# Expert results kept in tile order in DRAM: whole-tile stores, and gathers where rows are combined

**Trace summary.** How to read it: one execution, slowest core, us unless ns; L and a number is a source line. 1 busy time by engine, 2 the same in 40 slices (tenths; PEclk the granted TensorE clock), 3 DMA queues, 4 the chain that set the end, 5 groups by cost and what they waited for, 6 DMA issues and landing times.

```text
span 2603.6 us, 31103 instructions
## 1 busy us (share of the span) xinstructions
PE 2415.6 (93%) x12273; PEld 1860.2 (71%) x12273; DVE 1725.7 (66%) x2990; ACT 985.7 (38%) x1265; POOL 407.8 (16%) x292
## 2 busy tenths in 40 slices
PE   6999999688978999999899999989999999999997
PEld 4666776333344445777689999989999878777775
DVE  4635343543325566666428989899996678888886
ACT  4645441222113113773323343346554333333332
POOL 0000000111000000000000011133441334444530
PEclk9999999789999999999999999999999999999998
DMA  5235442799970102101223576689898899999992
GB/s 204 98 129 194 162 162 76 292 417 415 408 309 33 65 1 97 66 33 65 81 97 127 186 241 234 225 297 356 339 344 314 322 340 385 380 381 380 382 370 87
DMA packets 157694, 591.82 MB, mean 227 GB/s; under 512 B 15495, under 2 KB 81223, under 8 KB 124648
## 3 DMA queue, kind: packets, MB, share of 16 engines
q1 hardware_dynamic: 91168, 384.06, 39.2%
q0 software_dynamic: 41472, 142.63, 14.7%
q10 hardware_dynamic: 24904, 63.09, 6.3%
HBM read 535.20 MB, written 62.91 MB: 230 GB/s over the span
## 4 chain that ended last, share of the span: by engine, by line
PE 52%; DVE 24%; issue 10%; DMA 8%; ACT 4%; POOL 1%; ACTq 0%; DVEq 0%; POOLq 0%
DVE window L611 6%; PE P L2770 4%; PE P L2772 4%; PE P L2771 4%; DVE part L611 4%; PE P L2593 3%; PE P L2385 3%; DVE ug L1472 3%; DVE tmp L619 3%; DMA W<-in_w_up 2%; PE P L2181 2%; PE P L2182 2%; PE P L2183 2%; PE P L2446 2%; ACT part L2034 2%
## 5 line engine op out<-in xcount | busy, mean ns | idle before, releaser
L611 DVE TENSOR_TENSOR part<-raw,part 128x2048 fp32r<-128x2048 f32 x136 | 311.0, 2287 | 169.8 <-ACT part L2034 166.8
L2770 PE MATMUL P<-hr,part 128*128 128x384 f32 (+1 forms) x1136 | 397.2, 350 | 19.0 <-DVE part L611 18.3
L2771 PE MATMUL P<-hr,part 128*128 128x384 f32 (+1 forms) x1136 | 391.4, 345 | 0.0
L2772 PE MATMUL P<-hr,part 128*128 128x384 f32 (+1 forms) x1136 | 391.2, 344 | 0.0
L2893 POOL DMA_INDIRECT ug<-in_ur,sparse x128 | 178.6, 1396 | 1184.6 <-DVE window L1364 721.9
L2874 PE MATMUL P<-part,ge 128*128 128x512 f32 x768 | 302.5, 394 | 12.2 <-DVE part L611 11.5
L2875 PE MATMUL P<-part,ge 128*128 128x512 f32 x768 | 299.6, 390 | 0.0
L2876 PE MATMUL P<-part,ge 128*128 128x512 f32 x768 | 299.6, 390 | 0.0
L2034 ACT ACTIVATE part<-raw 128x2048 fp32r<-128x2048 f32 x136 | 260.6, 1916 | 102.9 <-PE P L2876 82.3
L2770 PEld LDWEIGHTS P<-hr,part 128*128 128x128 f32 x1136 | 214.4, 189 | 30.4 <-DVE part L611 24.6
L2771 PEld LDWEIGHTS P<-hr,part 128*128 128x128 f32 x1136 | 214.6, 189 | 4.9
(11 more groups left out here) (391 smaller groups left out, 4343.1 us busy)
## 6 DMA issues: line engine op xcount, KB each, us to landing
raw<-in_u SPq DMA_DIRECT2D x64, 1024.0 KB
raw<-in_vd SPq DMA_DIRECT2D x64, 1024.0 KB
W<-in_w_up SPq DMA_DIRECT2D x25, 2048.0 KB, 18.1
W<-in_w_in SPq DMA_DIRECT2D x18, 2048.0 KB, 8.6
W<-in_w_down SPq DMA_DIRECT2D x13, 2048.0 KB, 14.0
W<-in_ada_w SPq DMA_DIRECT2D x12, 2048.0 KB, 7.8
a_scratch<-gt ACTq DMA_DIRECT2D x128, 192.0 KB
w_scratch<-window ACTq DMA_DIRECT2D x12, 2048.0 KB, 12.7
```

Of the source, the lines that this page charges most:

```text
L611: return v.tensor_tensor(out=out_, in0=in0, in1=in1, op=op)
L2770: t.matmul(b, wh[:, k, js], HR[0][:, k, lo:S], start=k == 0, stop=False)
L2771: t.matmul(b, wh[:, k, js], HR[1][:, k, lo:S], start=False, stop=False)
L2772: ins = t.matmul(b, wl[:, k, js], HR[0][:, k, lo:S], start=False, stop=k == 7)
```

**Old kernel.**

- time, median of 3: 2602.18 us (2598.29 to 2605.34)
- the profiled execution: 2605.34 us, its span 2603.6 us
- PE / DVE / ACT / POOL busy: 93% / 66% / 38% / 16%
- DMA read / written over the span: 535.20 MB / 62.91 MB
- a 2 MiB load of gate and up weights, issue to landing: 18.1 us
- one indirect DMA of GpSimd in a later stage (`ug<-in_ur`), mean on POOL: 1396 ns

**Reference program.**

```python
def hierarchical_moe(h, w_rg, b_rg, w_re, b_re, w_gate, w_up, w_down):
    # top-1 of 4 groups, then top-2 of the 8 experts in that group
    ...
    combine = (jax.nn.one_hot(g_idx[:, 0], N_GROUPS, dtype=jnp.float32)[:, :, None]
               * within[:, None, :] * g_w[:, :, None]).astype(h.dtype)
    y = jnp.zeros_like(h)
    for g in range(N_GROUPS):
        sl = slice(g * EXPERTS_PER_GROUP, (g + 1) * EXPERTS_PER_GROUP)
        act = jax.nn.silu(jnp.einsum('nd,edf->nef', h, w_gate[sl])) * jnp.einsum('nd,edf->nef', h, w_up[sl])
        act = act * combine[:, g, :, None]
        y = y + jnp.einsum('nef,efd->nd', act, w_down[sl])
    return y
# x = x + y, and on to the second block
```

**Change tried.**

- Results stay in tile order: `y_rows` has 31 x 128 rows, and each tile is stored whole by a plain transfer from ScalarE's queue once both halves are evacuated. `ROW` and the arithmetic that made it are gone.
- Empty places get list entry 0, so every gather reads 128 rows, without bounds check.
- The position of each pair, tile * 128 + place, is kept in `PU`; the eight loads before the combination are gathers by `PU` from GpSimd.
- The 15 overflow tiles of `y_rows` are filled by GpSimd early in the program (after the twelfth projection, `pj_mm` 12) with finite values from the constants.
- In the loops of PE and DVE, `tile_in(i + 2)` comes ahead of the turn of the activations of tile i instead of behind it.
- The load into slot 5 no longer waits for the first gather.

```diff
--- before.py
+++ after.py
@@ -94,7 +94,7 @@
             return ctx.enter_context(nc.semaphore(name))
 
         s = {n: sem("s_" + n) for n in (
-            "const par z_v x0 x1 x2 x3 nsq nmm nv nw h_v pj_mm pj_a hn_v cv sc_a ada_v ada_mm ada_a att_mm att_a att_v "
+            "const par z_v zd x0 x1 x2 x3 nsq nmm nv nw h_v pj_mm pj_a hn_v cv sc_a ada_v ada_mm ada_a att_mm att_a att_v "
             "mg_mm mg_v op_mm op_v wr rt_mm rt_v rt_a ht_mm ht_a hd mi_mm mi_a mi_v mu_mm mu_a mu_v mt_mm mm_v md_mm md_a md_v "
             "gx0 gx1 gx2 ys0 ys1 ys2 cx lay rope ly_mm ly_v ly_a xg xw xp xa xv xy gy0 gy1 gy2 gy3 cb_mm cb_v "
             "kv_mm kk_a hm_a kp_mm ro_mm ro_v w4_key fl_mm fl_v fl_a hp_mm hp_a hp_v tt_mm tt_a sp_mm sp_a sp_v iv_mm iv_v "
@@ -151,7 +151,7 @@
         Wd = nc.dram_tensor("w_scratch", [12, 128, 128 * 32], f32).ap()
         Hd = nc.dram_tensor("h_rows", [S, D], f32).ap()
         Ad = nc.dram_tensor("a_scratch", [32, 128, 4 * 384], f32).ap()
-        Yd = nc.dram_tensor("y_rows", [2 * S, D], f32).ap()
+        Yd = nc.dram_tensor("y_rows", [128 * NT, D], f32).ap()
 
         def reg(at, n):
             assert at + n <= NA
@@ -206,11 +206,10 @@
         LGT = small(512)
         NE, OVF, CUM, CU2 = (small(32) for _ in range(4))
         AA, SL, TL, IX = (small4(32) for _ in range(4))
-        PF = small(16)
-        LST, ROW = (kept[:, lo:lo + 32].bitcast(u32)[:, 0:NT] for lo in (16, 64))
-        TIF = small(8)
+        PF, PU = small(24), kept[:, 8:16].bitcast(u32)
+        LST = kept[:, 16:48].bitcast(u32)[:, 0:NT]
+        TIF = small(4)
         EI = small(NX_ * 32).rearrange("p (o n) -> p o n", o=NX_)
-        EF2, EF3 = (small(32)[:, 0:NT] for _ in range(2))
         EF, EU = small(16), kept[:, 48:64].bitcast(u32)
         assert base[0] <= 8 * S
         HT = tiles(8, 8).rearrange("p (q c) n -> p q (c n)", q=4)
@@ -777,11 +776,6 @@
 
             dve.wait_ge(s["wr"], 32)
             rt(tt(WR, WR, par("gf1").unsqueeze(2).broadcast_to([128, 8, 36]), MUL), "wrg")
-            rt(v.tensor_copy(TIF[:, 4:8], TID[:, :]))
-            rt_wait()
-            rt(ts(TIF[:, 0:4], TIF[:, 4:8], 1.0, None, ADD))
-            rt_wait()
-            rt(ts(TIF[:, 4:8], TIF[:, 4:8], 1.0 + S, None, ADD))
             for x in (("ga", 6), ("ga", 7), ("w", 5)):
                 low_part(x)
             for c in range(8):
@@ -885,10 +879,16 @@
             rt_wait()
             rt(v.tensor_reduce(out=PF[:, 0:16], in_=LGT.rearrange("p (n e) -> p n e", e=32), axis=AX.X, op=ADD))
             rt_wait()
+            rt(stt(PF[:, 16:24], PF[:, 8:16], 128.0, PF[:, 0:8], MUL, ADD))
+            dve.wait_ge(s["wr"], 32)
+            rt(v.tensor_copy(TIF, TID[:, :]))
+            rt_wait()
+            rt(v.tensor_copy(PU, PF[:, 16:24]), "pu")
             rt(tt(OS, iota.unsqueeze(1).broadcast_to([128, 8, 128]), PF[:, 0:8].unsqueeze(2).broadcast_to([128, 8, 128]), EQ_))
             rt(tt(OT[:, :, 0:NT], iota[:, 0:NT].unsqueeze(1).broadcast_to([128, 8, NT]), PF[:, 8:16].unsqueeze(2).broadcast_to([128, 8, NT]), EQ_))
             rt_wait()
-            rt(tt(OT[:, :, 0:NT], OT[:, :, 0:NT], TIF.unsqueeze(2).broadcast_to([128, 8, NT]), MUL), "lists")
+            rt(tt(OT[:, :, 0:NT].rearrange("p (k q) n -> p k q n", k=2), OT[:, :, 0:NT].rearrange("p (k q) n -> p k q n", k=2),
+                  TIF.unsqueeze(1).unsqueeze(3).broadcast_to([128, 2, 4, NT]), MUL), "lists")
             rt(tt(EI, CUM.unsqueeze(1).broadcast_to([128, NX_, 32]), iota[:, 0:NX_].unsqueeze(2).broadcast_to([128, NX_, 32]), ALU.is_le))
             rt(v.tensor_copy(NX[:, 0:1], CUM[:, 31:32]), "nx")
             rt_wait()
@@ -898,15 +898,7 @@
             rt_wait()
             rt(v.tensor_copy(EU[:, 0:NX_], EF[:, 0:NX_]), "ei")
             dve.wait_ge(s["rt_mm"], 4)
-            rt(ts(EF2, bank[6][:, 0:NT], 0.5, 4096.0, ALU.is_lt, MUL))
-            rt_wait()
-            rt(ts(EF3, bank[6][:, 0:NT], S + 0.5, -float(S), GT_, MUL))
-            rt(stt(EF2, bank[6][:, 0:NT], -1.0, EF2, ADD, ADD))
-            rt_wait()
-            rt(tt(EF3, EF3, EF2, ADD))
-            rt(v.tensor_copy(ROW, EF2))
-            rt_wait()
-            rt(v.tensor_copy(LST, EF3), "lst")
+            rt(v.tensor_copy(LST, bank[6][:, 0:NT]), "lst")
             dve.wait_ge(s["rt_a"], 4)
             rt(v.reciprocal(SM[:, :, 1:2], SM[:, :, 0:1]))
             dve.wait_ge(s["rt_a"], 5)
@@ -1025,11 +1017,11 @@
             tile_in(1)
             tile_up(0)
             for i in range(NP):
+                if i + 2 < NP:
+                    tile_in(i + 2)
                 dve.wait_ge(s["mt_mm"], i + 1)
                 dve.wait_ge(s["md_mm"], 2 * i - 2)
                 v.tensor_copy(AV[i % 2], k2(bank[4][:, 0:256])).then_inc(s["mm_v"], 1)
-                if i + 2 < NP:
-                    tile_in(i + 2)
                 if i in (1, 2):
                     context(i - 1)
                 if i in FL_VE:
@@ -1829,6 +1821,9 @@
                 act.wait_ge(s["md_mm"], 2 * i + 1)
                 act.wait_ge(s[f"ys{i % 3}"], 16 * (i // 3))
                 a.activation(YS[i % 3][:, 0:512], bank[5], ACT.Copy).then_inc(s["md_a"], 1)
+                act.wait_ge(s["md_a"], i + 1)
+                act.wait_ge(s["md_v"], i + 1)
+                a.dma_start(Yd[i * 128:(i + 1) * 128, :], YS[i % 3]).then_inc(s[f"ys{i % 3}"], 16)
                 if i + 1 < NP:
                     tile_up(i + 1)
                 if i == 3:
@@ -1849,7 +1844,9 @@
                 x = Port(eng, act.had)
                 for i in range(3):
                     x.wait_ge(s[f"ys{i}"], 16 * (6 if i < 1 else 5))
+                x.wait_ge(s["zd"], 16 * NX_)
                 for j in range(NX_):
+                    i = NP + j
                     x.wait_ge(s["xp"], 6 * j + 1)
                     a.activation(XT[0][:, 0:4, :], k4(bank[0]), ACT.Copy).then_inc(s["xa"], 1)
                     x.wait_ge(s["xp"], 6 * j + 3)
@@ -1857,15 +1854,10 @@
                     x.wait_ge(s["xp"], 6 * j + 5)
                     x.wait_ge(s["xy"], 16 * j)
                     a.activation(YS[0][:, 0:512], bank[5], ACT.Copy).then_inc(s["xa"], 1)
+                    x.wait_ge(s["xa"], 3 * j + 3)
+                    x.wait_ge(s["xv"], 4 * j + 4)
+                    a.dma_start(Yd[i * 128:(i + 1) * 128, :], YS[0]).then_inc(s["xy"], 16)
                 x.wait_ge(s["xy"], 16 * NX_)
-
-            for i in range(3):
-                act.wait_ge(s[f"ys{i}"], 16 * (6 if i < 1 else 5))
-            act.wait_ge(s["mi_mm"], 2 * NP)
-            act.wait_ge(s["md_mm"], 2 * NP)
-            for q in range(4):
-                for x in range(2):
-                    a.dma_start(GY[q][x], Yd[x * S + q * 128:x * S + q * 128 + 128, :]).then_inc(s[f"gy{q}"], 16)
 
             def keys(kind, i=0):
                 if kind == "cb":
@@ -2885,29 +2877,19 @@
         def pool_program(eng):
             gp = Port(eng)
 
-            def some_rows(dst, src, idx, sem_):
-                return g.indirect_dma_start(out=dst, out_offset=None, in_=src, in_offset=bass.IndirectOffsetOnAxis(ap=idx, axis=0),
-                                            bounds_check=S - 1, oob_is_err=False).then_inc(sem_, 16)
-
             def rows(dst, src, idx, sem_):
                 return g.indirect_dma_start(out=dst, out_offset=None, in_=src, in_offset=bass.IndirectOffsetOnAxis(ap=idx, axis=0)).then_inc(sem_, 16)
 
 
             gp.wait_ge(s["const"], 16)
+            gp.wait_ge(s["pj_mm"], 12)
+            for i in range(NP, NT):
+                nc.gpsimd.dma_start(Yd[i * 128:(i + 1) * 128, :], CST[:, :]).then_inc(s["zd"], 16)
             gp.wait_ge(s["rt_v"], mark["lst"])
             gp.wait_ge(s["hd"], 64)
-            def results(src, idx, sem_):
-                return g.indirect_dma_start(out=Yd, out_offset=bass.IndirectOffsetOnAxis(ap=idx, axis=0), in_=src, in_offset=None,
-                                            bounds_check=2 * S - 1, oob_is_err=False).then_inc(sem_, 16)
-
-            for i in range(NP + 5):
-                if i < NP:
-                    gp.wait_ge(s["mi_mm"], 2 * (i - 2))
-                    some_rows(GX[i % 3], Hd, LST[:, i:i + 1], s[f"gx{i % 3}"])
-                if i >= 5:
-                    gp.wait_ge(s["md_a"], i - 4)
-                    gp.wait_ge(s["md_v"], i - 4)
-                    results(YS[(i - 5) % 3], ROW[:, i - 5:i - 4], s[f"ys{(i - 5) % 3}"])
+            for i in range(NP):
+                gp.wait_ge(s["mi_mm"], 2 * (i - 2))
+                rows(GX[i % 3], Hd, LST[:, i:i + 1], s[f"gx{i % 3}"])
 
             gp.wait_ge(s["rt_v"], mark["nx"])
             more = eng.value_load(NX[0:1, 0:1], min_val=0, max_val=NX_)
@@ -2916,11 +2898,17 @@
                 x.wait_ge(s["mi_mm"], 2 * NP)
                 for j in range(NX_):
                     x.wait_ge(s["xp"], 6 * j)
-                    some_rows(GX[0], Hd, LST[:, NP + j:NP + 1 + j], s["xg"])
-                    x.wait_ge(s["xa"], 3 * j + 3)
```

(16 more changed lines are left out.)

**After the run.** Run time went up by 0.70%.

The changed kernel takes 2620.18 us (median of four, 2619.78 to 2621.09) where the kernel before takes 2601.86 us (median of four, 2598.29 to 2605.34): 18.3 us slower, ratio 1.0070, 95% interval 1.0056 to 1.0084. The two profiled executions lie closer, 2620.24 and 2605.34 us, spans 2618.4 and 2603.6 us. These 14.8 us can be followed in the traces.

What follows compares the result with a forecast made beforehand. It took the DMA engines, fully busy at 418 GB/s through the expert tiles, as the bound. 20 - 1 + 1 - 2 - 0.5 - 5.5 = 12 us slower than 2602.2 gave 2614 us; it predicted 2613 us, range 2602 to 2624.

Steps and rivals of the forecast that it cites:

- more DMA bytes in the expert tiles: Expert tiles: 8.4 MB more at 418 GB/s costs 20 us; skipped packets that go away give back about 1 us.
- an early fill: Zero rows, 7.9 MB, written where the DMA engines are mostly idle; 1 us allowed for a collision.
- a freed weight load and shorter lists: Before the first tile: two weight loads run early, worth about 2 us; shorter list arithmetic gives 0.5 us.
- cheaper transfers behind the last tile: After the expert tiles: a plain last store and gathers in place of loads together give back 5.5 us.
- the way to no slowdown: Unseen slack in weight loads absorbs half the added traffic and the tail gives back 8 us: about 2599 us.
- the last store would land sooner: At the end: the last indirect store took 8.27 us; a plain one of 512 KB lands in perhaps 5.
- gathers would bring the first pair of results 2 us sooner than plain loads: Before the combination: eight gathers, issued over about 1.2 us each, deliver the first pair sooner than eight loads; 2 us.
- The order of `tile_in`: Expert tiles: PE is not the limit, so the new order frees PE time that nobody needs.

**Why the prediction was right in direction and range, and which steps missed.**

The forecast was 12 us slower (2613 us, range 2602 to 2624), as the sum of more DMA bytes in the expert tiles (+19 net), an early fill (+1), a freed weight load and shorter lists (-2.5), and cheaper transfers behind the last tile (-5.5). Two of its figures do not follow from its own terms: the sum ends at 2614 us and not at 2613, and the way to no slowdown comes out near 2602 us, not 2599. The kernel became 18.3 us slower, 2601.86 to 2620.18 us, ratio 1.0070 (1.0056 to 1.0084).

**The main cause, the bytes, was named rightly.** The changed kernel had lost 15.1 us by the last addition of the combination. The added DMA traffic of the expert tiles cost 10.7 us of it, read at the last tile, the freed load 2.6, and the transfers and products behind the last tile 4.7; 2.9 us came back ahead of the last tile. During the expert tiles 96 MiB of weights stream with the DMA engines fully busy. Gathering the empty places and storing whole tiles puts 8.4 MB more in the same queues. Two kernels show it. Both have the load held and the order of `tile_in` (the transposes of a tile's input) put back; the second also skips the empty places again in gathers and stores. It therefore scatters its results by GpSimd and fills more of `y_rows` early. The last tile's result is evacuated at 758.17 us with the bytes and at 747.48 us without, 10.7 us, and the last addition of the combination comes 8.9 us earlier. Their ratios to the kernel before are 1.0044 (1.0027 to 1.0060) and 1.0018 (1.0008 to 1.0027). The weights' queue passed 36.79 MB in 100 us with the bytes and 38.57 MB without. The Trainium skill, "DMA: Bandwidth & Descriptors", section "Queues, rings and completion order", says that each DMA engine takes turns between the queues that have work for it, a packet at a time. These traces fit it, as the weights' share of the engines was 92.7% without the bytes and 87.0% when other queues had more to move; the turns themselves they do not show.

**Its price was mis-sized.** The step "8.4 MB at 418 GB/s is 20 us, skipped packets give back 1" came out at 10.7 us. The rate of before was taken as the rate of after, and the 1 us for skipped packets was worked out from no row. While results left by scatter the full engines moved 408 to 414 GB/s in 600 to 700 us, with plain whole-tile stores 424 to 425. Over 228 us that difference of 2.6% is 6 us given back. Further, in the kernel without the bytes the engines were not quite full in 700 to 740 us (share 0.98, 393 GB/s, where the kernel with them moved 426), which is 2 us more. That leaves an estimate of 12 us, beside the 10.7 us measured.

**The freed load had the wrong sign.** The step "two weight loads ahead of the first tile are worth 2 us" failed. With the load held back again the kernel took ratio 1.0042 instead of 1.0070, and the last tile was evacuated 2.6 us earlier. In a second pair of kernels, with the old order of `tile_in`, the ratios were 1.0044 and 1.0069 and the step 4.7 us. The intervals of each pair overlap a little; both pairs point the same way. Two loads did go ahead, as forecast, at 473.43 and 484.60 us. The first ran beside the stores of h, which the gathers read: they landed in 6.5 us (median) instead of 3.1, and the last only at 484.6 us. So the shorter list, ready 2.3 us earlier than before, brought nothing: the first gather started at 485.42 us, and at 483.53 with the load held. The second load ran beside this gather, which the first tile waits for: it took 8.60 us, and about 4.5 us with the load held. Together the first tile started 6 us later (494.06 and 488.10 us). The early loads had filled the ring of six slots, which then could not move until that late tile had used its first weights: the DMA engines were 0.75 and 0.81 busy in 490 to 500 and 500 to 520 us, and 1.00 and 1.01 with the load held. I had counted what the load brings forward, and not that it competes with the one transfer that starts everything.

**The tail did not give back 5.5 us but cost 4.7.** The step was that the last store would land sooner (8.27 us down to 5) and that gathers would bring the first pair of results 2 us sooner than plain loads. From the last evacuation to the last addition of the combination it takes 33.0 us before and 37.7 us after. The last store was to land in perhaps 5 us; it took 10.43 us, since it shares the engines with the weight loads of the next stage (373 GB/s in 760 to 770 us), where the scatter of the used rows had taken 8.27 us. In two other kernels that scatter took 9.01 and 10.15 us, so little of it is owed to the plain store. The 3.1 us that I started from was the landing of another store, at a quieter time. Counted from the evacuation, the store costs 1.4 us more. The gathers bring the first pair 1.5 us later than loads; with plain loads in their place the first product stood 5.3 us behind the store's landing instead of 6.8. The forecast had started from a row of the kernel before, 8.29 us from the loads to the products, and taken it for the first pair; it is the second's. The first pair was already in use at 764.90 us, 5.3 us behind the store's landing:

```profile
764.90 3.81 PE L2509 MATMUL P<-tmp,arena 128*128 128x128 f32 x32 [0.91 <-DMA arena<-y_rows]
```

So there was nothing for the gathers to gain. The rest, 1.8 us, is in PE's products. The kernel before entered them like this (window around its first products; PEclk is the third number from the right):

```profile
765.00:775.00 10.00, 9.40 (x75) 8.33 (x76) 3.87 (x5) 1.88 (x2) 0.00 (x0) 1.00 0.71 279
```

and the changed kernel like this:

```profile
775.00:785.00 10.00, 6.80 (x37) 6.83 (x38) 0.97 (x2) 0.00 (x0) 4.80 (x6) 0.56 0.96 356
```

Before, PE worked until shortly ahead of the combination and started it at the full clock. After, it had nothing to do from 772.6 to 778.2 us, and the mean granted clock of 775 to 785 us was 0.56, close to the lower of the two levels, 1.2 of 2.4 GHz; the first 64 products took 10.04 us where 7.65 us (3.81 + 3.84) were enough before. That the idle time is what lowered the clock fits both traces; no kernel was run that keeps PE busy there.

**Two steps held.** The order of `tile_in` brought and cost nothing that could be measured: 1.0069 with the old order against 1.0070. It does not free PE time, as I had written: PE waits 0.94 us more in a tile, which hides under the weights. In a kernel that skipped the empty places both ways, with the new order and the freed load, PE was what set the pace in part of the tiles, and there this wait was on its chain. The early fill of the overflow tiles costs nothing that shows: the list for the first gather was ready at 482.5 us, earlier than the 484.8 us of before.

**The sum at the last tile.** 749.84 us before; 747.48 us with all but the bytes; 758.17 us with the bytes; 757.64 us with the new order; 760.23 us with the freed load: -2.4, +10.7, -0.5, +2.6, together +10.4 us. No run settles the -2.4; 1.1 us of it stand at the first tile, which starts at 488.09 us instead of 489.18. Then +4.7 us behind it, 15.1 us, of which 14.8 us are left at the end of the profiled executions. The forecast came within range by luck, because its overpriced bytes (by 8 us) stood against a tail and a freed load mis-signed by 10 and 5 us. The single traces vary by 2 to 3 us in these steps (the first gather with the freed load landed at 494.0 and, with the old order, at 496.6 us). The 3.5 us between 14.8 and the medians' 18.3 are within the spread of the kernel before (2598.29 to 2605.34 us) and are not explained by any row.

**What to carry to other kernels.**

Where a weight stream keeps the DMA engines full, a transfer that looks off the path is paid in the time that the stream loses; price it as the share of the engines it takes per tile, and take the rate from a run of the new mix where one can be had (here 414 GB/s became 425). A load brought forward into a short ring gained nothing here once the ring was full, and it lost by running beside the small transfers that let the first consumer start. A transfer's landing time holds for what runs beside it (3.1 and 10.43 us for a store of the same 512 KB): take it from a row of the same moment. And where several transfers are waited for in turn, see which of them a row of the chain shows: the 8.29 us taken for the first pair of results belonged to the second.

**What the runs showed of the hardware that I had not expected.**

- With the engines full, all queues together moved 408 to 414 GB/s where results were scattered by GpSimd and 424 or 425 where they were stored plainly (600 to 700 us), while skipping half of each gather changed it only from 425 to 424. In 600 to 700 us the counts of packets under 512 B were 452, 815 and 1206 for no skips, skipped gathers, and both. So the number of skipped packets alone does not explain it. Whether the cost lies in the skipped writes or in writes through that queue was not tried.
- A plain whole-tile store of 512 KB was not much dearer here than a scatter of its used half. With gathers skipping in both, and the freed load and the new order in both, the last tile was evacuated at 756.61 us with whole stores and at 751.42 us with the scatter: 5.2 us for 16 stores, where 4.2 MB at 425 GB/s would be 9.9 us. Part of that is PE's pace in the kernel with the scatter, whose chain hardly waited for weights.
- Gathers whose empty places all read the same row of DRAM did not lower the rate of the engines (425 GB/s in 600 to 700 us).
